# Partition swaps, the skip term and the way of y in an S5 block

**Profiler page.** One profiled execution on the slowest core, in us unless ns is written; L12 is line 12 of the kernel. 1 busy time (PEld: TensorE's weight loads), 2 busy tenths in 40 slices (PEclk: granted clock), 3 DMA queues, 4 the chain that ended last, 5 costly groups with the idle time before them and its releaser, 6 DMA issues.

```text
span 1479.8 us, 19975 instructions
## 1 busy us (share of the span) xinstructions
PE 1409.1 (95%) x7897; PEld 855.5 (58%) x7897; DVE 435.3 (29%) x819; ACT 228.2 (15%) x503; POOL 91.0 (6%) x176
## 2 busy tenths in 40 slices
PE   4999999899999999999999999999999999999995
PEld 2788888688888844544544544445445444454442
DVE  5889999210010311211211211112112111121012
ACT  5533334200000100000000000000000000000013
POOL 3123332200000000000000000000000000000000
PEclk9999999899999999999999999999999999999998
DMA  8178897569335278999999999999999999999993
GB/s 237 28 178 163 161 194 183 132 206 391 119 125 212 117 297 342 425 425 428 424 426 427 423 430 425 425 427 425 427 427 424 429 425 425 430 425 422 413 424 105
DMA packets 136517, 479.83 MB, mean 324 GB/s; under 512 B 44992, under 2 KB 100384, under 8 KB 103040
## 3 DMA queue, kind: packets, MB, share of 16 engines
q1 hardware_dynamic: 114352, 451.32, 77.4%
q10 hardware_dynamic: 17472, 17.93, 4.0%
q0 software_dynamic: 4640, 9.87, 3.8%
HBM read 471.48 MB, written 7.59 MB: 324 GB/s over the span
## 4 chain that ended last, share of the span: by engine, by line
PE 68%; DMA 27%; SPq 2%; issue 1%; ACT 1%; DVE 1%; POOL 0%; DVEq 0%; POOLq 0%; ACTq 0%
DMA arena<-in_moe_w_down 25%; PE bank L1127 19%; PE bank L1153 14%; PE bank L1040 13%; PE bank L831 8%; PE bank L1083 2%; PE bank L1098 2%; PE bank L955 1%; PE bank L895 1%; PE bank L904 1%; PE bank L1206 1%; PE bank L822 1%; PE bank L841 1%; DMA arena<-in_meta_tokens 1%; PE bank L947 1%
## 5 line engine op out<-in xcount | busy, mean ns | idle before, releaser
L1127 PE MATMUL bank<-arena 128*64 128x512 f32 x2048 | 447.8, 595 | 4.9 <-issue 3.3
L1127 PEld LDWEIGHTS bank<-arena 128*64 128x64 f32 x2048 | 148.7, 137 | 288.8 <-issue 286.9
L1153 PE MATMUL bank<-arena 128*64 128x512 f32 x960 | 209.3, 594 | 17.0 <-DMA arena<-in_moe_w_down 17.0
L1667 DVE TENSOR_TENSOR arena<-arena,bank 128x512 f32<-128x512 f32 x120 | 82.5, 688 | 444.9 <-PE bank L1098 444.9
L1040 PE MATMUL bank<-arena 128*128 128x256 f32 x896 | 196.8, 380 | 0.0
L1040 PEld LDWEIGHTS bank<-arena 128*128 128x128 f32 x896 | 169.2, 190 | 22.4
L831 PE MATMUL bank<-arena 128*128 128x272 f32 x512 | 151.3, 415 | 3.0 <-issue 3.0
L1153 PEld LDWEIGHTS bank<-arena 128*64 128x64 f32 x960 | 69.5, 137 | 146.3 <-issue 146.0
L1083 PE MATMUL bank<-arena 128*128 128x128 f32 x1024 | 119.7, 275 | 0.0
L1083 PEld LDWEIGHTS bank<-arena 128*128 128x128 f32 x1024 | 116.9, 192 | 0.8 <-issue 0.8
L1098 PE MATMUL bank<-arena 128*128 128x256 f32 x480 | 115.9, 392 | 0.0
(11 more groups left out here) (198 smaller groups left out, 867.8 us busy)
## 6 DMA issues: line engine op xcount, KB each, us to landing
arena<-in_moe_w_gate SPq DMA_DIRECT2D x64, 2048.0 KB, 18.9
arena<-in_moe_w_up SPq DMA_DIRECT2D x64, 2048.0 KB, 23.4
arena<-in_moe_w_down SPq DMA_DIRECT2D x64, 2048.0 KB, 26.0
arena<-in_s_w_glu SPq DMA_DIRECT2D x14, 2048.0 KB, 13.1
arena<-in_s_w_in ACTq DMA_DIRECT2D x6, 2048.0 KB, 10.3
arena<-k_dram POOLq DMA_DIRECT2D x128, 64.0 KB, 4.0
arena<-in_s_w_in SPq DMA_DIRECT2D x2, 2048.0 KB, 11.3
arena<-in_s_w_glu ACTq DMA_DIRECT2D x2, 2048.0 KB, 12.1
```

What stands on the lines that cost most here:

```text
L1127: last = pe.matmul(bank[j % 2][SL * i:SL * i + SL, :], xg[:, KT // 2 * half + k, SL * (j % 2):SL * (j % 2) + SL], gu_slot((2 * g + i) % 8) ...
L1153: last = pe.matmul(bank[4 + c % 2][SL * i:SL * i + SL, :], hid[i][:, f, :], dn_slot(u % 8)[:, f % 2, 512 * c:512 * c + 512], start=(f == 0 ...
L1667: dve.tensor_tensor(two_k, two_k, bank[6 + k % 2][:, :], ADD).then_inc(s_acc, 1)
```

**Old kernel.**

| | us |
|---|---|
| median of 3 executions | 1479.75 (1479.08 to 1480.8) |
| the profiled execution: time | 1481.53 |
| the profiled execution: span | 1479.8 |
| TensorE busy over the span | 1409.1 (95%) |
| VectorE busy | 435.3 (29%) |
| ScalarE busy | 228.2 (15%) |
| GpSimd busy | 91.0 (6%) |

**Task.**

```python
def s5_mixer(h, w_in, a_re, a_im, log_dt, b_re, b_im, c_re, c_im, d_skip, w_glu):
    u = (h @ w_in).reshape(bsz, t_len, 128, 16)           # 128 groups of 16 channels
    dt = exp(log_dt)[:, None]
    abar = exp(a_re * dt) * (cos(a_im * dt) + i sin(a_im * dt))   # 64 complex states a group
    bbar = (abar - 1) / a * b
    x[t] = abar * x[t-1] + bbar @ u[t]                     # diagonal recurrence over time
    y[t] = real(c @ x[t]) + d_skip * u[t]
    z = gelu(y)
    vg = z @ w_glu
    return vg[..., :2048] * sigmoid(vg[..., 2048:])

h = concat([meta_tokens, x])                               # 16 + 256 tokens, 2048 wide
h = h + s5_mixer(rms_norm(h, norm_mix), ...)
h = h + hier_moe(rms_norm(h, norm_ffn), ...)               # 4 groups of 8 experts, top 1 group, top 2 experts
return rms_norm(h, norm_final)[:, 16:]
```

**Change tried.** The signed swap of the two partition halves is made by ScalarE, with two copies of 64 partitions each for s (out of PSUM) and for z, and TensorE's two `turn` products of a tile are gone. The skip term d * u is no longer computed by ScalarE and added by VectorE: eight small products put d on the diagonal of the lag-0 block, so that T holds it. T's transfers bring only the blocks on and below the diagonal; the rest of the T tiles is zeroed once by GpSimd, and the zeros in DRAM are gone. y comes back from DRAM straight into z. The stores and fetches of y move from SyncE's queue to GpSimd's, behind those of T, up to tile 14; tile 15's stay with SyncE.

```diff
--- before.py
+++ after.py
@@ -266,7 +266,7 @@
         u_dram = [nc.dram_tensor(f"u_dram{i}", (P, T), F32).ap() for i in range(2)]
         y_dram = [nc.dram_tensor(f"y_dram{i}", (P, N), F32).ap() for i in range(2)]
-        k_dram = [nc.dram_tensor(f"k_dram{i}", (H, GT, (2 * L - 1) * H), F32).ap() for i in range(2)]
+        k_dram = [nc.dram_tensor(f"k_dram{i}", (H, GT, L * H), F32).ap() for i in range(2)]
         x_steps = a["x"].rearrange("b (c s) d -> (b s) c d", s=L)
         w_in = a["s5_w_in"].rearrange("a (k p) (n w) -> p (a n) k w", p=P, w=256)
         w_glu = a["s5_w_glu"].rearrange("a (k p) (n w) -> p (a n) k w", p=P, w=256)
@@ -341,20 +341,19 @@
                                  u_dram[j % 2].rearrange("(g h) (s c) -> s h g c", g=GT, s=L)[s]
                                  ).then_inc(s_uch, 16)
-            def y_send(m, j):
+            def y_send(m, j, done):
                 sp.wait_ge(s_yev, m + 1)
                 need(sp, s_ych, (m - 1) * (16 * GT))
-                sp.dma_start(y_dram[j % 2], flat(y_sb[j % 2])).then_inc(s_yout, 16)
-
-            def y_fetch(m, j):
-
-                sp.wait_ge(s_yout, (m + 1) * 16)
+                sp.dma_start(y_dram[j % 2], flat(y_sb[j % 2])).then_inc(done, 16)
+
+            def y_fetch(m, j, done):
+
                 for g in range(GT):
-                    sp.dma_start(y_ch[j % 4][H * g:H * g + H].rearrange("h (t c) -> h t c", t=L),
+                    sp.dma_start(z_of(m)[H * g:H * g + H].rearrange("h (t c) -> h t c", t=L),
                                  y_dram[j % 2].rearrange("(t h) (g c) -> g h t c", t=L, g=GT)[g]
-                                 ).then_inc(s_ych, 16)
+                                 ).then_inc(done, 16)
             def k_send(m, j):
@@ -362,7 +361,7 @@
                 sp.wait_ge(s_kev, m + 1)
                 need(sp, s_tin, (m - 1) * (16 * L))
                 for i in range(4):
-                    sp.dma_start(k_dram[j % 2][:, 2 * i:2 * i + 2, (L - 1) * H:],
+                    sp.dma_start(k_dram[j % 2][:, 2 * i:2 * i + 2, :],
                                  k_sb[j % 2][32 * i:32 * i + H]).then_inc(s_kout, 16)
             u_send(0, 0)
@@ -380,12 +379,15 @@
                     u_send(m + 3, j + 3)
                 if m + 2 < KT:
                     k_send(m + 2, j + 2)
-                y_send(m, j)
                 if m + 3 < KT:
                     u_fetch(m + 3, j + 3)
-                y_fetch(m, j)
-
-            sp.wait_ge(s_z, KT)
+
+            y_send(KT - 1, KT - 1, s_ylout)
+            sp.wait_ge(s_ylout, 16)
+            y_fetch(KT - 1, KT - 1, s_ylast)
+
+            sp.wait_ge(s_ych, (KT - 1) * (16 * GT))
+            sp.wait_ge(s_ylast, 16 * GT)
             for i in range(2):
                 sp.dma_start(in_slot(2 + i), w_glu[:, 1 + 8 * i]).then_inc(ring[2 + i], 16)
@@ -482,16 +484,10 @@
             step(pool.memset(ident, 0.0))
             step(pool.affine_select(out=ident, in_=ident, compare_op=ALU.not_equal, fill=1.0, base=0,
                                     pattern=[[-1, P]], channel_multiplier=1))
-            step(pool.memset(turn, 0.0))
-            step(pool.affine_select(out=turn, in_=turn, compare_op=ALU.not_equal, fill=1.0, base=-NS,
-                                    pattern=[[-1, P]], channel_multiplier=1))
-            step(pool.affine_select(out=turn, in_=turn, compare_op=ALU.not_equal, fill=-1.0, base=NS,
-                                    pattern=[[-1, P]], channel_multiplier=1))
             step(pool.iota(iota, pattern=[[1, SL]], base=0, channel_multiplier=0,
                            allow_small_or_imprecise_dtypes=True))
             step(pool.tensor_scalar(notfirst, iota[:, 0:C], 1.0, None, ALU.min))
@@ -507,13 +503,6 @@
             pool.tensor_scalar(c_nat[:, :, 2, :], c_nat[:, :, 0, :], -1.0, None, ALU.mult).then_inc(s_cneg, 1)
             pool.tensor_scalar(c_nat[:, :, 1, :], c_nat[:, :, 1, :], -1.0, None, ALU.mult).then_inc(s_cneg, 1)
-            pool.wait_ge(s_kz0, 1)
-            for i in range(2):
-                pool.dma_start(k_dram[i][:, :, 0:(L - 1) * H],
-                               turned_part.rearrange("p g q h -> p (g q h)")[0:H, 0:GT * (L - 1) * H].rearrange(
-                                   "p (g x) -> p g x", g=GT)).then_inc(s_kz, 16)
-            pool.wait_ge(s_kz, 16 * 2)
-
             pool.wait_ge(s_hev, KT)
             pool.wait_ge(s_sq, 3)
             pool.dma_start(w_router[:, :, 0:EG], a["moe_w_coarse"].rearrange("a (k p) e -> p (a k) e", p=P)
@@ -523,17 +512,43 @@
             pool.dma_start(b_router[:, 0:EG], a["moe_b_coarse"].to_broadcast((P, EG))).then_inc(s_router, 16)
             pool.dma_start(b_router[:, EG:], a["moe_b_fine"].to_broadcast((P, E))).then_inc(s_router, 16)
+            pool.wait_ge(s_bct, 16)
+            for i in range(2):
+                pool.memset(t_sb[i], 0.0).then_inc(s_tz, 1)
+
             def t_fetch(m, j):
+                pool.wait_ge(s_tz, 2)
                 need(pool, s_tin, m * (16 * L))
                 pool.wait_ge(s_kout, (m + 1) * (16 * 4))
                 need(pool, s_y, m - 1)
                 for q in range(L):
-                    pool.dma_start(t_sb[j % 2][H * q:H * q + H], k_dram[j % 2][:, :, H * q:H * q + P]
-                                   ).then_inc(s_tin, 16)
+                    pool.dma_start(t_sb[j % 2][H * q:H * q + H, :, P - H * (q + 1):P],
+                                   k_dram[j % 2][:, :, 0:H * (q + 1)]).then_inc(s_tin, 16)
+
+            def y_send(m, j):
+
+                pool.wait_ge(s_yev, m + 1)
+                need(pool, s_ych, (m - 1) * (16 * GT))
+                pool.dma_start(y_dram[j % 2], flat(y_sb[j % 2])).then_inc(s_yout, 16)
+
+            def y_fetch(m, j):
+
+                pool.wait_ge(s_yout, (m + 1) * 16)
+                for g in range(GT):
+                    pool.dma_start(z_of(m)[H * g:H * g + H].rearrange("h (t c) -> h t c", t=L),
+                                 y_dram[j % 2].rearrange("(t h) (g c) -> g h t c", t=L, g=GT)[g]
+                                 ).then_inc(s_ych, 16)
             for m in range(KT):
-                t_fetch(m, m % 4)
+                t_fetch(m, m)
+                if m >= 3:
+                    y_fetch(m - 3, m - 3)
+                if m >= 2:
+                    y_send(m - 2, m - 2)
+            y_fetch(KT - 3, KT - 3)
+            y_send(KT - 2, KT - 2)
+            y_fetch(KT - 2, KT - 2)
             def residuals(it):
@@ -584,12 +599,6 @@
                 act.activation(h_nat[0:TR[t], t, :], h_nat[0:TR[t], t, :], ACT.Square,
                                accum_out=stat3[0][0:TR[t], t:t + 1]).then_inc(s_sq, 1)
-            def d_times_u(m, j):
-                act.wait_ge(s_uev, m + 1)
-                act.activation(z_of(m).rearrange("p (s c) -> p s c", s=L),
-                               u_sb[j % 2].rearrange("p (s c) -> p s c", s=L)[:, :, MC:C],
-                               ACT.Copy, scale=d_skip[:, bass.ds(m, 1)]).then_inc(s_du, 1)
-
             def y_out(m):
                 act.wait_ge(s_y, m + 1)
@@ -615,6 +624,7 @@
                 need(act, s_k, m - 1)
                 act.activation(b_now[j % 2], b1[:, bass.ds(m * GT, GT), :], ACT.Copy).then_inc(s_bnow, 1)
+                act.activation(d_now[j % 2], fold, ACT.Copy, scale=d_skip[:, bass.ds(m, 1)]).then_inc(s_dnow, 1)
             def k_copy(m, j):
@@ -626,8 +636,16 @@
             def s_copy(m):
                 act.wait_ge(s_s, m + 1)
-                need(act, s_ch, m * 5 - 4)
+                need(act, s_ch, m * 5 - 3)
+                act.activation(flat(s_turned)[0:NS], bank[3][NS:P, 0:GT * C], ACT.Copy).then_inc(s_qs, 1)
+                act.activation(flat(s_turned)[NS:P], bank[3][0:NS, 0:GT * C], ACT.Copy, scale=-1.0).then_inc(s_qs, 1)
                 act.activation(flat(s_sb), bank[3][:, 0:GT * C], ACT.Copy).then_inc(s_sev, 1)
+
+            def z_turn(m):
+
+                act.wait_ge(s_zz, m + 1)
+                act.activation(flat(z_turned)[0:NS], flat(zz)[NS:P], ACT.Copy).then_inc(s_qz, 1)
+                act.activation(flat(z_turned)[NS:P], flat(zz)[0:NS], ACT.Copy, scale=-1.0).then_inc(s_qz, 1)
             def sines(m, j):
                 act.wait_ge(s_fr, m + 1)
@@ -657,21 +675,21 @@
             act.wait_ge(s_rho, 4)
             act.wait_ge(s_x0, 3)
             act.wait_ge(s_bce, 16)
+            act.wait_ge(s_fold, 1)
             b_slice(0, 0)
             b_slice(1, 1)
-            d_times_u(0, 0)
             k_copy(0, 0)
             gt_copy(0)
             sines(0, 0)
-            d_times_u(1, 1)
             s_copy(0)
-            d_times_u(2, 2)
             k_copy(1, 1)
             gt_copy(1)
             def gelu(i):
-                act.wait_ge(s_z, 4 * i + 4)
+                act.wait_ge(s_ych, min(4 * i + 4, KT - 1) * (16 * GT))
+                if i == 3:
+                    act.wait_ge(s_ylast, 16 * GT)
```

(64 more changed lines are left out.)

**Forecast.** TensorE was taken to pace the S5 tiles, with VectorE becoming an equal bound, and transfers to bound the chain behind 230 us. Gains of 4.5 us in the tiles and 2 us at the end made 6.5: 1473.3 us, range 1465 to 1480.5.

**Outcome.** The kernel needs nearly the same time, 0.16% less.

| | before | after |
|---|---|---|
| median (lowest to highest), 20 executions each | 1480.82 us (1478.48 to 1484.07) | 1478.47 us (1476.91 to 1480.23) |
| span of the profiled execution | 1479.8 us | 1478.5 us |

The ratio is 0.9984, 95% interval 0.9978 to 0.9990: a gain of 2.35 us, where 6.5 us was forecast.

A forecast was written before the change was run, and what follows sets the result against it.

The forecast's parts named there:

- the 4.5 forecast: Twelve full S5 tiles, about 77 to 230 us: a tile of 12.35 us gives 0.38 us, twelve 4.5 us.
- TensorE sets a tile's pace and loses two swap products of 0.46 us: S5 tiles: TensorE is busy all 12.73 us; without two swap matmuls 0.92 us goes, leaving about 12.2 to 12.3.
- the eight products of 16 columns: TensorE in each S5 tile: the matmuls adding diagonal d are bound by issue and cost 0.3 to 0.45 us.
- VectorE as an equal bound: S5 tiles: VectorE loses its 0.42 us add, falls to about 11.6 us busy, some 12.3 with gaps.
- ScalarE and the swap of z: S5 tiles: ScalarE gains four half-height copies, stays under 7 us; z's swap is ready before VectorE finishes its product in between.
- 2 us of gain at the end: Behind 230 us: gain left after weighing the earlier last K store against GpSimd's added y transfers.
- an earlier last store of K: Behind 230 us: taking y off SyncE frees the last K store earlier, perhaps 5 us.
- the work that the move of y gives GpSimd at the end: Behind the last T: GpSimd works off three y tiles serially; the last gelu needs them, with limited GLU products to fill.
- The feared price of 1 us a y fetch on GpSimd: Slower case: 1 us instead of 0.52; three fetches delay the last gelu 12 us, about 1485 us; slower 0.13.

The follow-up runs named there:

- the same kernel: The changed kernel with all y stores and fetches back on SyncE's queue, fetched straight into z; 1483.43 us, ratio 1.0014, and 1483.59 us when run once more.

**Why the forecast of 6.5 us met a gain of 2.35 us.**

The main cause: the S5 tiles gained 6.7 us, but the stretch behind them, forecast to gain 2 us, lost 3.5. There GpSimd worked off the y tiles 12, 13 and 14 one after another, and that cost 6.3 us: moving only tile 13's y back to SyncE gave 1472.22 us instead of 1478.47. With it moved, the stretch behind tile 11 was 3.8 us shorter than before (63.58 against 67.36 us); in the changed kernel it was 3.5 us longer (70.85). A smaller loss lay at the head, where GpSimd's loads of c came earlier and delayed the meta tokens. Holding them back gave 1476.42 us instead of 1478.47; with both corrections the kernel took 1470.90 us, a gain of 10.3 us over the kernel before (1481.16 us on that chip). That the time stayed inside the forecast range was in part luck: the tiles gained 2.2 us more than the 4.5 forecast, while the end had the wrong sign and the head was left out.

- **TensorE sets a tile's pace and loses two swap products of 0.46 us: right; the price of the eight products of 16 columns was too high.** It was forecast at 0.3 to 0.45 us, which made 12.2 to 12.3 us a tile (12.1 to 12.3 by these terms). In early tiles the products lengthened the step from the block products to the next transposes from 0.55 to 0.67 us, so they cost 0.12, and 12.73 - 0.92 + 0.12 = 11.93 us is what an early tile took (11.94). Later tiles took 12.09 us, because the transposes waited for VectorE there (0.17 us in one of them).
- **VectorE as an equal bound: right in kind for the later tiles, too slow in size.** It was forecast 11.6 us busy and 12.3 us long with its gaps. It was 11.63 to 11.64 busy, but in 11.94 to 12.09 us: a smaller part of its gaps stayed. So a tile gave 0.61 us, not 0.38 (6.68 us over eleven tiles). How much of it the swap, the skip term and the fewer bytes of T each gave was not measured by a run; the split is read from the traces.
- **ScalarE and the swap of z: right.** ScalarE was busy 6.25 us of a tile, forecast under 7, and in the tiles shown TensorE idled for no more than 0.12 us.
- **2 us of gain at the end: wrong, and this is the step that sank the sum.** The forecast set an earlier last store of K (the blocks of T) against the work that the move of y gives GpSimd at the end, and weighed them wrongly. Taking y off SyncE did bring tile 15's output product nearer: 41.6 us behind that of tile 11 instead of 44.6. But from there to the GLU loop it took 29.25 us instead of 22.8. A y fetch cost GpSimd 0.54 us to issue, near the 0.52 forecast, so not its price but the order did it: the fetch of tile 12, the store and fetch of 13, the store and fetch of 14 in one queue, with a landing of about 2 us between a store and its fetch, and tile 15's store waiting for the fetch of 13. The last gelu then left TensorE idle for 3.88 us, and after that wait its clock stood mostly at 1.2 GHz (0.57 granted over 7.2 us), so 32 records took 10.19 us; with tile 13 on the other queue all 80 records ran in 17.43 us, 0.218 us each, so 32 of them take 7.0. The wait itself and the slow clock behind it thus make 7.1 us. The Trainium skill, in "TensorE: Matmul & The Clock Gate", Part 1, says that the throttled state is the default and that activity releases it; the trace agrees, with 0.57 granted up to 292 us and 1.00 from there to 296 us, TensorE being busy all the while.
- **The head was not in the forecast at all, a second step that failed.** It counted the time from the first full tile on and took all ahead of it as unchanged. The change also dropped GpSimd's set-up of the swap matrix and the zeros, so the two 512 KB loads of c were issued 2.0 us earlier; and VectorE's reduction that lays out the identity for d put 0.27 us in front of the first input product. In the four traces of kernels with the early loads the meta tokens took 13.98, 12.64, 13.51 and 13.36 us to land; in the three with the late ones, 12.09, 11.63 and 11.92. With the dropped steps put back and nothing else, the time fell from 1478.47 to 1476.42 us; on top of the correction at the end, by 1.3 us, which five executions of each do not set apart from scatter. So the late landing is shown, and its price of 1.3 to 2.1 us is rough. The Trainium skill's page "DMA: Bandwidth & Descriptors", section "Issuing engines are not separate DMA queues", says that transfers started by ScalarE, SyncE or GpSimd all run on the same 16 DMA engines and interleave; that fits the meta tokens' landing 1.9 us later in the trace of the changed kernel.
- **The feared price of 1 us a y fetch on GpSimd did not come:** 52 of them averaged 540 ns, and from 150 to 226 us GpSimd was busy for 56.9 of 76 us.

What stays open: how much of the head's loss is the landing and how much the input product behind it, which took 10.32 us in the changed kernel's trace and 9.06 before, but between 8.97 and 10.61 in the traces of five further variants, without a pattern by the loads. Up to tile 0's output product the four traces with early loads took 88.21 to 91.28 us, the two changed kernels with late ones 87.57 and 88.81, so single traces do not price the head.

**What to carry to other kernels.**

When work leaves an engine that is not the bottleneck, look at what that engine does next: here it issued loads 2 us earlier, and the load that everything waited for landed 1.9 us later. When transfers move to another queue, check the last iterations by themselves: in the loop there was time enough, while behind it the same queue had three tiles in series in front of the last consumer, and splitting them over two queues gave 6.3 us. A wait of TensorE can cost more than its length: the 3.88 us idle here was followed by about 3 us more at the lower clock.

**What the runs showed of the hardware.**

- Eight 4-byte products of 16 columns into four groups of output partitions added 0.12 us to TensorE's chain, where eight of 128 columns take 0.55 us from their start to the next instruction: they are between four and five times cheaper, not eight.
- With 22 transfers a tile in SyncE's queue, in a tile of 12.08 us, the same kernel took 1475.5 to 1475.9 us in two of its eleven executions and 1482.0 to 1486.1 in nine. In a trace of the longer kind a store of u, issued 3.8 us behind a 2 MB load, took 7.75 us to land; its fetch came 2.00 us too late, and that tile was 5.6 us longer. In a trace of the shorter kind the store left ahead of the load and landed in 1.8 us.
